# FFN input products: high weights meet both halves of the tokens in one 512-column matmul, and the halves of a bank are added on reading

## The chip, the cores and the metric

The kernel runs on one core of one Trainium2 chip. The metric is the device time of one execution in microseconds. The profile has a span (first to last recorded instruction) a little below that time. TensorE is called PE, its weight loads PEld, VectorE DVE, ScalarE ACT, GpSimd POOL, and the queue that issues the loads SP.

## The reference, cut to what matters

A first block (mLSTM, differential attention, a mixture of 32 experts) is followed by two layers. Each layer has a gated feed-forward network (FFN) before and another after its mixer, so there are four FFNs. 256 tokens, model width 1024, inner width `D_FF` = 2816:

```python
def swiglu(x, w_in, w_out):
    a, b = jnp.split(x @ w_in, 2, axis=-1)
    return (jax.nn.silu(a) * b) @ w_out

for l in range(DEPTH_2):      # two layers
    x = x + 0.5 * rmsnorm_2(swiglu(rmsnorm_2(x, ffn1_pre_g_2), w_ffn1_in_2[l], w_ffn1_out_2[l]), ...)
    ...                       # the mixer
    x = x + 0.5 * rmsnorm_2(swiglu(rmsnorm_2(x, ffn2_pre_g_2[l]), w_ffn2_in_2[l], w_ffn2_out_2[l]), ffn2_post_g_2[l])
```

All inputs are float32. The kernel computes most products by splitting both operands: x = x_hi + x_lo and w = w_hi + w_lo, where the hi part is the value rounded to the type fp32r and lo is the rest in the same type. The product is w_hi·x_hi + w_hi·x_lo + w_lo·x_hi; the term w_lo·x_lo is dropped.

## The kernel before, in words

Layout. Activations of an FFN input are held transposed, as 8 blocks (`KT`) of 128 model rows by 256 tokens (`T`). A weight unit is 128 x 2048 floats, 1 MB. A unit of the input matrix holds, for 8 blocks of 128 model rows, 256 columns: 128 of the gate half (a) and the 128 of the other half (b) that belong to them. There are 22 such units (`FT`) in an FFN, called in.0 to in.21. The output matrix has 11 units, out.0 to out.10.

Loading. SP loads units in their order into a ring of 6 slots (`load_units`, L489). The load into a slot waits until the unit six places earlier has been given back, which for an input unit is the moment its product is complete in its bank.

Splitting. For each unit but the first two of an FFN (`WHOLE_UNITS` = 2, multiplied unsplit at L1530), ACT rounds the unit into one of four hi buffers (`unit_hi`, L1487, `m.whi_r`), and DVE subtracts and writes the lo part into the ring slot itself (`unit_lo`, L1494). A hi buffer can be written again when the unit four places earlier has been given back. The tokens are split once for each FFN: `m.hT_r` is hi, `m.hTlo_r` is lo (L1676, L1742).

Input products. `split_columns` computes one unit into one PSUM bank of 512 columns. Columns 0 to 255 are a for 256 tokens and columns 256 to 511 are b. For each of these two and for each of the 8 blocks it issues three matmuls of 256 columns, in the order w_hi·x_hi, w_hi·x_lo, w_lo·x_hi. That is 48 matmuls for a unit, each with a weight load of its own, 20 units in each FFN.

Reading. In the loop over i, ACT makes the hi part of unit in.(i+3), waits for the bank of in.i and applies Silu to its half a (L1644) into `m.fe[i % 2]`. DVE makes the lo part of in.(i+3), multiplies the Silu result with half b straight from the bank (L1714), rounds it (L1716) and subtracts (L1717), which gives the two parts of the hidden rows (`ffn_hid`).

Output products. For the units out.0 to out.10 PE issues 24 matmuls of 512 columns each (L1603), then the bridge (square sums, root, scaling; L1693 to L1764) leads to the next stage.

Order. Each engine runs its instructions in the order in which they are written; the order is by hand. `LAYER_JOBS` lists all bank uses of a layer in order of PE's work; job number n gets bank n mod 8, and PE may write a bank when the job eight places earlier has been read (`B.claim`). `B.filled` and `B.drained` are the waits for a written and a read bank.

Of the kernel before, what the change touches and what calls it, by code (L numbers as in the profile page):

```python
# [8 lines left out]
P = 128  # L9
T = 256  # L10
TT = T // P
D = 1024
KT = D // P
UNIT = 2048
# [21 lines left out]
FT = FF // P  # L36
# [7 lines left out]
ALU = mybir.AluOpType  # L44
ACT = mybir.ActivationFunctionType
AX = mybir.AxisListType
F32 = mybir.dt.float32
# [5 lines left out]
HI_BUFFERS = AHEAD_UNITS + 1  # L53

FFN_HI_BUFFERS = HI_BUFFERS + 1
# [6 lines left out]
WHOLE_UNITS = 2  # L62
# [21 lines left out]
def place(jobs, banks):  # L84

    where, uses = {}, [0] * banks
    for i, name in enumerate(jobs):
# [41 lines left out]
    "pe": [("xturned", 4)]}  # L129


LAYER_JOBS = ([f"f1.n.{i}" for i in range(4)] + [f"f1.in.{i}" for i in range(FT)]
              + [f"f1.out.{n}.{t}" for n in range(2) for t in range(2)]
              + [f"mx.n.{i}" for i in range(4)]
              + [f"rq.{t}" for t in range(2)] + [f"rk.{t}" for t in range(2)]
# [16 lines left out]
              + [f"f2.n.{i}" for i in range(4)] + [f"f2.in.{i}" for i in range(FT)]  # L152
              + [f"f2.out.{n}.{t}" for n in range(2) for t in range(2)])


# [15 lines left out]


def ffn_units(f):
    return ([(f"{f}.in.{i}", f"{f}.in.{i}") for i in range(FT)]
            + [(f"{f}.out.{i}", None if i < FT // 2 - 1 else f"{f}.out.1.1") for i in range(FT // 2)])


# [194 lines left out]
def split(ap, n):  # L372

    return ap.rearrange("p (n b) -> p n b", n=n)
# [1102 lines left out]
def sofar(f, n):  # L1477

    return n if f == "f2" else 0
# [96 lines left out]
def ffn_tensor(pe, m, ps, B, U, F, f):  # L1576

    units = ffn_unit_names(f)
    split_units = ffn_split_names(f)
    jobs = [f"{f}.in.{i}" for i in range(WHOLE_UNITS)]  # L1580

    turn_half(pe, B, ps, m, F, f, 0)
    B.claim(pe, jobs[0])
    whole_half(pe, B, U, ps, m, jobs[0], units[0], 0,
               [F.at(("whole", "whole_act")[i % 2], FFN_BEFORE[f] + i // 2 + 1) for i in range(4)])
    turn_half(pe, B, ps, m, F, f, 1)
    B.claim(pe, jobs[1])
    whole_half(pe, B, U, ps, m, jobs[1], units[1], 0)
    whole_half(pe, B, U, ps, m, jobs[0], units[0], 1, [B.drained(f"{f}.n.{i}") for i in range(4)])
    whole_half(pe, B, U, ps, m, jobs[1], units[1], 1)  # L1590
    pe.wait_ge(*F.at("x_lo", FFN_BEFORE[f] + TT))
    for i in range(WHOLE_UNITS, FT):
        job = f"{f}.in.{i}"
        B.claim(pe, job)
        parts = unit_parts(pe, m, U, F, f, split_units, i - WHOLE_UNITS, m.whi_r, KT)
        split_columns(pe, B, ps, job, parts, (m.hT_r, m.hTlo_r))

    def out_matmuls(parts, kk, n, t):
        job = f"{f}.out.{n}.{t}"
        turns = passes_of([x[:, kk, t * P:(t + 1) * P] for x in (m.hid_r, m.hidlo_r)],  # L1600
                          [w[:, kk % 2, n * 512:(n + 1) * 512] for w in parts])
        for q, (x, w) in enumerate(turns):
            mm = pe.matmul(ps[B.bank(job)][:], x, w, start=kk + q == 0, stop=kk == FT - 1 and q == 2)  # L1603
        return mm

    for n in range(2):
        for t in range(TT):
            B.claim(pe, f"{f}.out.{n}.{t}")
    held_from = FT // 2 - HELD_UNITS
    for i in range(held_from):  # L1610
        parts = unit_parts(pe, m, U, F, f, split_units, FT + i - WHOLE_UNITS, m.whi_r, 2)
        for kk in (2 * i, 2 * i + 1):
            pe.wait_ge(*F.at("ffn_hid", sofar(f, FT) + kk + 1))
            for n in range(2):
                for t in range(TT):
                    mm = out_matmuls(parts, kk, n, t)
        mm.then_inc(U.parts_sem, 1)

    held = [unit_parts(pe, m, U, F, f, split_units, FT + i - WHOLE_UNITS, m.whi_r, 2) for i in range(held_from, FT // 2)]
    pe.wait_ge(*F.at("ffn_hid", sofar(f, FT) + FT))  # L1620
    for t in range(TT):
        for n in range(2):
            for i in range(held_from, FT // 2):
                for kk in (2 * i, 2 * i + 1):
                    mm = out_matmuls(held[i - held_from], kk, n, t)
                if (t, n) == (1, 1) and i < FT // 2 - 1:
                    mm.then_inc(U.parts_sem, 1)
            mm.then_inc(B.full(f"{f}.out.{n}.{t}"), 1)


def ffn_scalar(act, step, m, ps, B, U, F, f, gain, next_unit, next_columns):
    units = ffn_split_names(f)
    ffn_columns_scalar(act, m, ps, B, F, f, gain, 1)
    ffn_parts_scalar(act, m, B, F, f)
    unit_hi(act, m, U, F, units, 1, m.whi_r)
    for i in range(FT):
        if i:
            unit_hi(act, m, U, F, units, i + 1, m.whi_r)
        job, e = f"{f}.in.{i}", m.fe[i % 2]
        act.wait_ge(*B.filled(job))  # L1640
        if i >= 2:
            act.wait_ge(*F.at("ffn_hid", sofar(f, FT) + i - 1))

        act.activation(e, ps[B.bank(job)][:, 0:T], ACT.Silu).then_inc(F["ffn_silu"], 1)  # L1644
# [21 lines left out]
def ffn_parts_scalar(act, m, B, F, f):  # L1666

    for t in range(TT):
        tokens = slice(t * P, (t + 1) * P)
        if t == 0:  # L1670
            act.wait_ge(*F.at("whole", FFN_BEFORE[f] + 2))
            act.wait_ge(*F.at("whole_act", FFN_BEFORE[f] + 2))
        else:
            for i in range(4):
                act.wait_ge(*B.drained(f"{f}.n.{i}"))
        act.activation(m.hT_r[:, :, tokens], m.hfull[:, :, tokens], ACT.Copy).then_inc(F["x_hi"], 1)  # L1676


OUT_ORDER = {"f1": ((0, 0), (1, 0), (0, 1), (1, 1)), "mx": ((0, 0), (0, 1), (1, 0), (1, 1)),
# [23 lines left out]
def ffn_vector(dve, step, m, ps, B, U, F, f, gain, post, next_unit, next_columns, post_landed=None):  # L1703
# [4 lines left out]
    for i in range(FT):  # L1708
        if i:
            unit_lo(dve, m, U, F, f, units, i + 1, m.whi_r)  # L1710
        job = f"{f}.in.{i}"
        bank, e = ps[B.bank(job)], m.fe[i % 2]
        dve.wait_ge(*F.at("ffn_silu", sofar(f, FT) + i + 1))
        dve.tensor_tensor(e, e, bank[:, T:2 * T], ALU.mult).then_inc(B.free(job), 1)  # L1714
        dve.wait_ge(*B.drained(job))
# [21 lines left out]
def ffn_parts_vector(dve, m, F, f):  # L1737

    for t in range(TT):
        tokens = slice(t * P, (t + 1) * P)  # L1740
        dve.wait_ge(*F.at("x_hi", FFN_BEFORE[f] + t + 1))
        dve.tensor_tensor(m.hTlo_r[:, :, tokens], m.hfull[:, :, tokens], m.hT_r[:, :, tokens].bitcast(F32),  # L1742
                          ALU.subtract).then_inc(F["x_lo"], 1)


def bridge_vector(dve, m, ps, B, F, f, post, weight, next_columns):
# [534 lines left out]
def mix_vector(dve, step, m, ps, B, U, F, next_unit, next_columns):  # L2281
# [242 lines left out]
    for j in range(NEXT_UNITS["mx"]):  # L2524
# [8 lines left out]
             for n, k in (("ss", 2), ("rstd", 2), ("xn", 2), ("pss", 4), ("prstd", 2), ("x", 2))}  # L2533
# [3 lines left out]
             "a_max": 2, "a_sink": 2, "a_sink_exp": 2, "a_exp": 32, "ap": 2, "ssd_y": 8, "ysum": 8})  # L2537
LAYER_PER.update({"unit_hi": SPLITS, "unit_lo": SPLITS, "mx.hi": 8, "mx.cols": 8, "turned": 12,
                  "whole": 4, "whole_act": 4, "x_hi": 4, "x_lo": 4, "end_hi": 3, "end_lo": 3, "cs_copies": 3,
                  "sum_hi": 4, "sum_lo": 4, "ffn_hid": 2 * FT, "ffn_silu": 2 * FT})  # L2540

LAYER_BEFORE = {f"f2.{n}": 2 for n in ("pss", "prstd", "x", "ss", "rstd", "xn")}

DVE_STEPS, ACT_STEPS, POOL_STEPS = 109, 2, 19


def lay_out(sb, both):

    m = type("Views", (), {})()
# [18 lines left out]
    with both(F32R) as sb_f32r:  # L2568
        rows_r = sb_f32r("rows_parts", TT * D)
        hT_r, ring_r, area_r = (sb_f32r("columns_parts", KT * T), sb_f32r("ring_parts", SLOTS * UNIT),  # L2570
                                sb_f32r("work_parts", 2 * FT * T + KT * T + FFN_HI_BUFFERS * UNIT))
# [81 lines left out]
    W = Memory(area)  # L2653
    R = Memory(area_r)
    shared_r = [R.take(UNIT) for _ in range(HI_BUFFERS)]
    m.hid_r, m.hidlo_r, m.hTlo_r = split(R.take(FT * T), FT), split(R.take(FT * T), FT), split(R.take(KT * T), KT)
# [422 lines left out]
```

## Time and profile before

| | before |
|---|---|
| median of 3 runs | 2196.34 us (2195.5 to 2198.22) |
| the profiled execution | 2194.24 us, its span 2192.5 us |
| PE, PEld busy | 92 %, 74 % of the span |
| DVE, ACT busy | 48 %, 33 % |
| the four stretches of input products (in.2 to in.21) | 4 x 115.19 us, 960 matmuls each |
| the four stretches of output products | 4 x 59.88 us, 264 matmuls each |

How to read it. A matmul's recorded duration contains its way through the array, and the next one starts before it ends, so the pace of PE is the distance from start to start, or a stretch divided by its matmuls. The chain of work that ended last is followed back from the last instruction: at each step to what released it, or to the instruction before it on its engine. A line of the page such as L1516 can be a helper's line that several callers share: L1516 stands in `split_columns`, which the FFNs, the mixer and the first block use.

### The profile page before, as it was taken

Reading aid. Unit: us, or ns where it says so; the run is one execution under the profiler, and the core shown is the slowest. Engines: PE = TensorE matmul, PEld = TensorE weight load, DVE = VectorE, ACT = ScalarE, POOL = GpSimd, SP = SyncE. Lnnn points to the kernel's source line nnn. Section 1 sums busy time; section 2 is a strip of 40 time slices with the busy share of each in tenths; the row PEclk is TensorE's granted clock in tenths of the full one; section 3 lists DMA queues with packets and bytes.
Section 4 is the critical chain, followed back from the end, with each engine's and each line's share of the span. In section 5 each row is a group of like instructions: output and inputs, shape, how many; then the busy total and the mean of one; then the engine's idle time right before and its main releaser. Section 6 shows DMA issues by size and latency. Waiting matters only on the chain.

```text
span 2192.5 us, 30798 instructions
## 1 busy us (share of the span) xinstructions
PE 2010.1 (92%) x13110; PEld 1632.0 (74%) x13110; DVE 1056.5 (48%) x1327; ACT 727.6 (33%) x964; POOL 50.4 (2%) x99
## 2 busy tenths in 40 slices
PE   8988777676779999999999999999999999999998
PEld 7973221112169978987799999899879888898997
DVE  5751110011154646637566555465475465665653
ACT  5521000000043444333443433434344333534332
POOL 0010000000000000000000000000000000001000
PEclk9989777778799999999999999999999999999999
DMA  6568999999983654523344555445545333354552
GB/s 271 195 248 336 421 420 421 421 421 421 421 330 138 231 183 177 180 99 113 115 173 173 187 182 192 167 151 215 193 168 192 116 116 124 128 191 176 190 178 94
DMA packets 66900, 486.10 MB, mean 222 GB/s; under 512 B 7424, under 2 KB 7424, under 8 KB 8544
## 3 DMA queue, kind: packets, MB, share of 16 engines
q1 hardware_dynamic: 65632, 476.25, 56.7%
q0 software_dynamic: 1152, 8.16, 1.0%
q8 instruction: 91, 1.49, 0.3%
q14 instruction: 25, 0.20, 0.0%
HBM read 483.33 MB, written 1.05 MB: 221 GB/s over the span
## 4 chain that ended last, share of the span: by engine, by line
PE 78%; DMA 10%; SPq 6%; DVE 2%; ACT 2%; issue 1%; POOL 0%; DVEq 0%; ACTq 0%; POOLq 0%
PE bank L1516 36%; PE bank L1603 11%; PE bank L456 10%; DMA work<-in_w_experts 9%; PE bank L1816 8%; SPq L1416 6%; PE bank L1530 3%; PE bank L1344 1%; PE bank L1374 1%; PE bank L1067 1%; PE bank L1397 1%; PE bank L2046 1%; ACT rows L2188 1%; PE bank L1916 0%; PE bank L1943 0%
## 5 line engine op out<-in xcount | busy, mean ns | idle before, releaser
L1494 DVE TENSOR_TENSOR ring_parts<-ring,work_parts 128x2048 fp32r<-128x2048 f32 x200 | 458.1, 2292 | 307.6 <-ACT work_parts L1487 307.2
L1516 PE MATMUL bank<-work_parts 128*128 128x256 f32 x2240 | 581.2, 283 | 0.0
L1487 ACT ACTIVATE work_parts<-ring 128x2048 fp32r<-128x2048 f32 x200 | 382.1, 1912 | 270.9 <-PE bank L1603 120.7
L1516 PE MATMUL bank<-columns_parts,work_parts 128*128 128x256 f32 x1472 | 419.1, 285 | 2.5 <-DVE rows_parts L675 1.9
L1516 PE MATMUL bank<-columns_parts,ring_parts 128*128 128x256 f32 x1472 | 417.8, 284 | 0.0
L1516 PEld LDWEIGHTS bank<-work_parts 128*128 128x128 f32 x2240 | 411.6, 192 | 0.1
L1516 PEld LDWEIGHTS bank<-columns_parts,work_parts 128*128 128x128 f32 x1472 | 283.6, 193 | 3.7 <-DVE ring_parts L664 2.3
L1516 PEld LDWEIGHTS bank<-columns_parts,ring_parts 128*128 128x128 f32 x1472 | 283.4, 193 | 0.0
L1603 PE MATMUL bank<-work_parts 128*128 128x512 f32 x704 | 217.4, 389 | 0.0
L1374 PE MATMUL bank<-work 128*32 128x512 f32 x640 | 126.1, 885 | 61.8 <-DMA work<-in_w_experts 61.8
L1516 PE MATMUL bank<-rows_parts,work_parts 128*128 128x256 f32 x640 | 182.5, 285 | 0.0
L456 PE MATMUL bank<-columns,ring 128*128 128x256 f32 x768 | 168.6, 380 | 0.0
L456 PEld LDWEIGHTS bank<-columns,ring 128*128 128x128 f32 x768 | 145.1, 190 | 21.8 <-issue 2.2
L1603 PEld LDWEIGHTS bank<-work_parts 128*128 128x128 f32 x704 | 132.2, 188 | 27.4
L1374 PEld LDWEIGHTS bank<-work 128*32 128x32 f32 x640 | 15.9, 128 | 167.4 <-DMA work<-in_w_experts 161.5
L1603 PE MATMUL bank<-ring_parts,work_parts 128*128 128x512 f32 x352 | 137.0, 389 | 0.0
L1516 PE MATMUL bank<-rows_parts,ring_parts 128*128 128x256 f32 x448 | 126.8, 283 | 0.0
L1516 PEld LDWEIGHTS bank<-rows_parts,work_parts 128*128 128x128 f32 x640 | 123.7, 193 | 1.7 <-issue 1.6
L1644 ACT ACTIVATE work<-bank 128x256 f32<-128x256 f32 x88 | 33.6, 382 | 266.1 <-PE bank L1516 252.1
L1301 DVE TENSOR_TENSOR work<-work,bank 128x512 f32<-128x512 f32 x8 | 5.5, 690 | 230.1 <-PE bank L1374 230.1
L1816 PE MATMUL bank<-work_parts 128*128 128x512 f32 x320 | 116.1, 394 | 0.0
L1397 PE MATMUL bank<-work 128*32 128x512 f32 x448 | 70.5, 719 | 38.0 <-DMA work<-in_w_experts 32.5
(368 smaller groups left out, 2437.7 us busy)
## 6 DMA issues: line engine op xcount, KB each, us to landing
ring<-in_w_layers SPq DMA_DIRECT2D x242, 1024.0 KB, 4.8
work<-in_w_experts SPq DMA_DIRECT2D x136, 1024.0 KB, 26.8
ring<-in_w_experts SPq DMA_DIRECT2D x48, 1024.0 KB, 26.7
ring<-in_w_first SPq DMA_DIRECT2D x16, 1024.0 KB, 4.9
columns<-in_w_experts SPq DMA_DIRECT2D x8, 1024.0 KB, 26.5
work<-in_post POOLq DMA_DIRECT2D x3, 1024.0 KB, 5.0
work<-in_second POOLq DMA_DIRECT2D x1, 2944.0 KB, 11.6
work<-in_first SPq DMA_DIRECT2D x1, 1805.5 KB, 11.4
```

What stands on the lines that cost most here:

```text
L456: mm = pe.matmul(ps[B.bank(job)][:, c * T:(c + 1) * T], w[:, k, c * P:(c + 1) * P], moving[:, k, :], start=k == 0, stop=k == KT - 1)
L1067: mm = pe.matmul(ps[B.bank(f"out.{n}.{t}")][:], x, w, start=kk + q == 0, stop=kk == KT - 1 and q == 2)
L1374: mm = pe.matmul(ps[bank][rows_of(e), :], m.hc[:, k, rows_of(e)], w[:, e, :], start=k == 0, stop=k == KT - 1)
L1397: mm = pe.matmul(ps[DOWN + n][rows_of(e), :], m.hidT[:, f * P + e * CAP:f * P + (e + 1) * CAP], w[:, e, :], start=f == 0, stop=f == 3)
L1416: sp.dma_start(m.expert_slots[slot_of(u)], experts[quad, u]).then_inc(landed[slot_of(u)], 16)
L1487: act.activation(his[j % len(his)], m.ring[U.slot(names[j])], ACT.Copy).then_inc(F["unit_hi"], 1)
L1494: dve.tensor_tensor(m.ring_r[slot], m.ring[slot], his[j % len(his)].bitcast(F32), ALU.subtract).then_inc(F["unit_lo"], 1)
L1516: mm = pe.matmul(out, w, x, start=k + n == 0, stop=k == KT - 1 and n == 2)
L1530: mm = pe.matmul(out, w[:, k, c * P:(c + 1) * P], m.hfull[:, k, t * P:(t + 1) * P], start=k == 0, stop=k == KT - 1)
L1603: mm = pe.matmul(ps[B.bank(job)][:], x, w, start=kk + q == 0, stop=kk == FT - 1 and q == 2)
L1644: act.activation(e, ps[B.bank(job)][:, 0:T], ACT.Silu).then_inc(F["ffn_silu"], 1)
L1816: mm = pe.matmul(ps[B.bank(job)][:], x, w, start=kk + n == 0, stop=kk == KT - 1 and n == 2)
```

## The change

Tokens. `m.hT_r` and `m.hTlo_r` give way to one tile `m.both_r`, 8 blocks of 512 columns: 256 of x_hi, then 256 of x_lo. The place for it comes from the third hi buffer, which moves to the tile `hT_r`; the work area keeps its size and the number of hi buffers stays four.

PE. `wide_columns` takes the place of `split_columns` for in.2 to in.21. A unit now has two jobs with a bank each, .a and .b. For each of the 8 blocks there is one matmul of 512 columns with w_hi over x_hi and x_lo, and one of 256 columns with w_lo over x_hi into columns 0 to 255. Columns 0 to 255 so hold w_hi·x_hi + w_lo·x_hi, columns 256 to 511 hold w_hi·x_lo. In the last block the two are issued in the other order. 32 matmuls instead of 48.

Reading. For each of the two banks ACT copies columns 256 to 511 out (a into `e`, b into the unused rows tile `m.xn`), and DVE adds columns 0 to 255 to it. Silu is applied to `e` in place after DVE's addition. DVE then multiplies the two, and goes on as before.

Order on ACT in one turn of the loop: hi part of in.(i+3), copy a, wait for DVE's addition of a, Silu, wait for bank b, copy b. On DVE: lo part of in.(i+3), addition a, addition b, multiplication, rounding, subtraction. in.0 and in.1 are read as before.

```diff
+def wide_columns(pe, B, ps, jobs, parts, both):
+    for c, job in enumerate(jobs):
+        B.claim(pe, job)
+        bank = ps[B.bank(job)]
+        for k in range(KT):
+            hi, lo = [w[:, k, c * P:(c + 1) * P] for w in parts]
+            if k < KT - 1:
+                pe.matmul(bank[:], hi, both[:, k, :], start=k == 0, stop=False)
+                pe.matmul(bank[:, 0:T], lo, both[:, k, 0:T], start=False, stop=False)
+            else:
+                pe.matmul(bank[:, 0:T], lo, both[:, k, 0:T], start=False, stop=False)
+                pe.matmul(bank[:], hi, both[:, k, :], start=False, stop=True).then_inc(B.full(job), 1)
...
     for i in range(WHOLE_UNITS, FT):
-        job = f"{f}.in.{i}"
-        B.claim(pe, job)
         parts = unit_parts(pe, m, U, F, f, split_units, i - WHOLE_UNITS, m.whi_r, KT)
-        split_columns(pe, B, ps, job, parts, (m.hT_r, m.hTlo_r))
+        wide_columns(pe, B, ps, [f"{f}.in.{i}.{n}" for n in "ab"], parts, m.both_r)
...
# ffn_scalar, in the loop over i, after unit_hi of in.(i+3); i < 2 as before
+            act.wait_ge(*F.at("ffn_hid", sofar(f, FT) + i - 1))
+            for n, out in (("a", e), ("b", m.xn[:, i % 2, 0:T])):
+                job = f"{f}.in.{i}.{n}"
+                act.wait_ge(*B.filled(job))
+                act.activation(out, ps[B.bank(job)][:, T:2 * T], ACT.Copy).then_inc(F["ffn_half"], 1)
+                if n == "a":
+                    act.wait_ge(*B.drained(job))
+                    act.activation(e, e, ACT.Silu).then_inc(F["ffn_silu"], 1)
...
# ffn_vector, in the loop over i, after unit_lo of in.(i+3); i < 2 as before
+            u = m.xn[:, i % 2, 0:T]
+            for k, (n, out) in enumerate((("a", e), ("b", u))):
+                job = f"{f}.in.{i}.{n}"
+                dve.wait_ge(*F.at("ffn_half", sofar(f, 2 * (FT - WHOLE_UNITS)) + 2 * (i - WHOLE_UNITS) + k + 1))
+                dve.tensor_tensor(out, out, ps[B.bank(job)][:, 0:T], ALU.add).then_inc(B.free(job), 1)
+            dve.wait_ge(*B.drained(f"{f}.in.{i}.b"))
+            dve.wait_ge(*F.at("ffn_silu", sofar(f, FT) + i + 1))
+            step(dve.tensor_tensor(e, e, u, ALU.mult))
         step(dve.tensor_copy(m.hid_r[:, i, :], e))
...
-    m.whi_r = [shared_r[0], shared_r[1], R.take(UNIT), shared_r[2]]
+    m.whi_r = [shared_r[0], shared_r[1], hT_r, shared_r[2]]
```

The bank list gets `f.in.i.a` and `f.in.i.b` for i from 2, 20 more jobs in each FFN, and a unit is given back when its bank .b is full.

## Rows read from the trace of the kernel before

**Rows 1.** The page's busy time, share and instruction count of each engine:

```profile
PE 2010.1 (92%) x13110; PEld 1632.0 (74%) x13110; DVE 1056.5 (48%) x1327; ACT 727.6 (33%) x964; POOL 50.4 (2%) x99
```

**Rows 2.** The chain that ended last: start us, us, what; around all four FFNs:

```profile
639.98 2.79 PE bank L1530 x25
642.77 115.19 PE bank L1516 x960
757.96 59.88 PE bank L1603 x264
...
1228.92 115.19 PE bank L1516 x960
1344.11 59.88 PE bank L1603 x264
...
1423.17 115.19 PE bank L1516 x960
1538.36 59.88 PE bank L1603 x264
...
2009.84 115.20 PE bank L1516 x960
2125.04 59.88 PE bank L1603 x264
```

**Rows 3.** Busy time by stretch, input then output products of the first FFN:

```profile
core 0: us, PE busy (x) PEld busy (x) DVE busy (x) ACT busy (x) POOL busy (x), PEclk, DMA share, GB/s
643.00:757.50 114.50, 114.50 (x957) 114.50 (x956) 68.42 (x81) 43.75 (x40) 0.00 (x0) 1.00 0.50 186
758.50:817.00 58.50, 58.50 (x260) 48.45 (x259) 26.55 (x16) 21.77 (x17) 1.75 (x4) 1.00 0.50 180
```

**Rows 4.** Timeline of PE (start us, us, what) where 256 columns pass to 512:

```profile
757.55 0.28 PE L1516 MATMUL bank<-work_parts 128*128 128x256 f32 x1
757.67 0.28 PE L1516 MATMUL bank<-columns_parts,ring_parts 128*128 128x256 f32 x1
757.79 0.40 PE L1603 MATMUL bank<-work_parts 128*128 128x512 f32 x1
758.03 0.40 PE L1603 MATMUL bank<-ring_parts,work_parts 128*128 128x512 f32 x1
```

**Rows 5.** The same view at the mixer, where 512 columns pass to 256:

```profile
889.52 0.39 PE L1816 MATMUL bank<-work_parts 128*128 128x512 f32 x1
889.74 0.28 PE L1516 MATMUL bank<-rows_parts,work_parts 128*128 128x256 f32 x1
889.86 0.28 PE L1516 MATMUL bank<-work_parts 128*128 128x256 f32 x1
```

**Rows 6.** Timeline of ACT, one turn of the loop over input units:

```profile
660.08 0.38 ACT L1644 ACTIVATE work<-bank 128x256 f32<-128x256 f32 x1 [3.57 <-PE bank L1516]
660.36 1.91 ACT L1487 ACTIVATE work_parts<-ring 128x2048 fp32r<-128x2048 f32 x1
```

**Rows 7.** Timeline of DVE, an early turn and the turn of rows 6:

```profile
641.45 2.29 DVE L1494 TENSOR_TENSOR ring_parts<-ring,work_parts 128x2048 fp32r<-128x2048 f32 x1 [0.59 <-ACT work_parts L1487]
643.66 0.41 DVE L1714 TENSOR_TENSOR work<-work,bank 128x256 f32<-128x256 f32 x1
...
660.49 0.42 DVE L1714 TENSOR_TENSOR work<-work,bank 128x256 f32<-128x256 f32 x1 [1.67 <-ACT work L1644]
660.95 0.29 DVE L1716 CAST work_parts<-work 128x256 fp32r<-128x256 f32 x1
661.27 0.42 DVE L1717 TENSOR_TENSOR work_parts<-work,work_parts 128x256 fp32r<-128x256 f32 x1
662.29 2.29 DVE L1494 TENSOR_TENSOR ring_parts<-ring,work_parts 128x2048 fp32r<-128x2048 f32 x1 [0.59 <-ACT work_parts L1487]
```

**Rows 8.** Timeline in the mixer, a hand-over from DVE to ACT:

```profile
1028.75 0.18 DVE L2442 TENSOR_SCALAR work<-work 128x16 f32<-128x16 f32 x1
1028.96 0.40 ACT L2188 ACTIVATE rows<-rows,work 128x128 f32<-128x128 f32 x1 [4.18 <-DVE work L2442]
```

**Rows 9.** The instructions of L1644, durations min/median/max in ns:

```profile
L1644 ACT ACTIVATE work<-bank x88: 360/384/387, 639.2 to 2125.1; 128x256 f32<-128x256 f32 x88
L1644 ACT ACT_TABLE_LOAD  x2: 1283/1283/1283, 1222.7 to 2003.6; - x2
```

**Rows 10.** The page's DMA issues: what, times, KB each, us to landing:

```profile
ring<-in_w_layers SPq DMA_DIRECT2D x242, 1024.0 KB, 4.8
```

More of the change, by code:

```diff
@@ L129, with ffn_in_jobs @@
     "pe": [("xturned", 4)]}
-LAYER_JOBS = ([f"f1.n.{i}" for i in range(4)] + [f"f1.in.{i}" for i in range(FT)]
+def ffn_in_jobs(f):
+    return [f"{f}.in.{i}" for i in range(WHOLE_UNITS)] + [f"{f}.in.{i}.{n}" for i in range(WHOLE_UNITS, FT) for n in "ab"]
+LAYER_JOBS = ([f"f1.n.{i}" for i in range(4)] + ffn_in_jobs("f1")
               + [f"f1.out.{n}.{t}" for n in range(2) for t in range(2)]
@@ L151 @@
               + [f"mx.out.{n}.{t}" for n in range(2) for t in range(2)]
-              + [f"f2.n.{i}" for i in range(4)] + [f"f2.in.{i}" for i in range(FT)]
+              + [f"f2.n.{i}" for i in range(4)] + ffn_in_jobs("f2")
               + [f"f2.out.{n}.{t}" for n in range(2) for t in range(2)])
@@ L173, in ffn_units @@
 def ffn_units(f):
-    return ([(f"{f}.in.{i}", f"{f}.in.{i}") for i in range(FT)]
+    return ([(f"{f}.in.{i}", f"{f}.in.{i}" if i < WHOLE_UNITS else f"{f}.in.{i}.b") for i in range(FT)]
             + [(f"{f}.out.{i}", None if i < FT // 2 - 1 else f"{f}.out.1.1") for i in range(FT // 2)])
@@ L1638, in ffn_scalar @@
             unit_hi(act, m, U, F, units, i + 1, m.whi_r)
-        job, e = f"{f}.in.{i}", m.fe[i % 2]
-        act.wait_ge(*B.filled(job))
-        if i >= 2:
-            act.wait_ge(*F.at("ffn_hid", sofar(f, FT) + i - 1))
-        act.activation(e, ps[B.bank(job)][:, 0:T], ACT.Silu).then_inc(F["ffn_silu"], 1)
+        e = m.fe[i % 2]
+        if i < WHOLE_UNITS:
+            job = f"{f}.in.{i}"
+            act.wait_ge(*B.filled(job))
+            act.activation(e, ps[B.bank(job)][:, 0:T], ACT.Silu).then_inc(F["ffn_silu"], 1)
+        else:
+            act.wait_ge(*F.at("ffn_hid", sofar(f, FT) + i - 1))
+            for n, out in (("a", e), ("b", m.xn[:, i % 2, 0:T])):
+                job = f"{f}.in.{i}.{n}"
+                act.wait_ge(*B.filled(job))
+                act.activation(out, ps[B.bank(job)][:, T:2 * T], ACT.Copy).then_inc(F["ffn_half"], 1)
+                if n == "a":
+                    act.wait_ge(*B.drained(job))
+                    act.activation(e, e, ACT.Silu).then_inc(F["ffn_silu"], 1)
     for j in range(FT + 1, len(units)):
@@ L1675, in ffn_parts_scalar @@
                 act.wait_ge(*B.drained(f"{f}.n.{i}"))
-        act.activation(m.hT_r[:, :, tokens], m.hfull[:, :, tokens], ACT.Copy).then_inc(F["x_hi"], 1)
+        act.activation(m.both_r[:, :, tokens], m.hfull[:, :, tokens], ACT.Copy).then_inc(F["x_hi"], 1)
 OUT_ORDER = {"f1": ((0, 0), (1, 0), (0, 1), (1, 1)), "mx": ((0, 0), (0, 1), (1, 0), (1, 1)),
@@ L1710, in ffn_vector @@
             unit_lo(dve, m, U, F, f, units, i + 1, m.whi_r)
[L1711 to L1715, printed above, removed]
+        e = m.fe[i % 2]
+        if i < WHOLE_UNITS:
+            job = f"{f}.in.{i}"
+            dve.wait_ge(*F.at("ffn_silu", sofar(f, FT) + i + 1))
+            dve.tensor_tensor(e, e, ps[B.bank(job)][:, T:2 * T], ALU.mult).then_inc(B.free(job), 1)
+            dve.wait_ge(*B.drained(job))
+        else:
+            u = m.xn[:, i % 2, 0:T]
[4 more added lines that the diff above has]
+            dve.wait_ge(*B.drained(f"{f}.in.{i}.b"))
+            dve.wait_ge(*F.at("ffn_silu", sofar(f, FT) + i + 1))
+            step(dve.tensor_tensor(e, e, u, ALU.mult))
         step(dve.tensor_copy(m.hid_r[:, i, :], e))
@@ L1741, in ffn_parts_vector @@
         dve.wait_ge(*F.at("x_hi", FFN_BEFORE[f] + t + 1))
[L1742 to L1743 removed]
+        dve.tensor_tensor(m.both_r[:, :, T + t * P:T + (t + 1) * P], m.hfull[:, :, tokens],
+                          m.both_r[:, :, tokens].bitcast(F32), ALU.subtract).then_inc(F["x_lo"], 1)
 def bridge_vector(dve, m, ps, B, F, f, post, weight, next_columns):
@@ L2655, in lay_out @@
     shared_r = [R.take(UNIT) for _ in range(HI_BUFFERS)]
-    m.hid_r, m.hidlo_r, m.hTlo_r = split(R.take(FT * T), FT), split(R.take(FT * T), FT), split(R.take(KT * T), KT)
-    m.whi_r = [shared_r[0], shared_r[1], R.take(UNIT), shared_r[2]]
+    m.hid_r, m.hidlo_r, m.both_r = split(R.take(FT * T), FT), split(R.take(FT * T), FT), split(R.take(KT * 2 * T), KT)
+    m.whi_r = [shared_r[0], shared_r[1], hT_r, shared_r[2]]
     W.at = R.at
```

6 lines of the change are left out of this document (3 added, 3 removed).

## The prediction

> **What bounds the kernel now.** I read the page's engine shares first: PE is busy 92 % of the span, no other compute engine over half [rows 1]. A busy share doesn't say that a stage waits for PE, so the chain that ended last comes second. In all four FFNs it lies on PE without a break: 960 matmuls of L1516 in 115.19 us, then 264 of L1603 in 59.88 us [rows 2]. The reader should see that nothing stands between these pieces, no wait for DVE, ACT or a load. So an FFN's time is PE's pace times its matmuls. Third come the stretches: PE's granted clock is 1.00, the level of 2.4 GHz, both where it streams 256 columns and where it streams 512; DVE is busy 68.42 us of 114.5 in the first, ACT 43.75 [rows 3].
>
> From the chain the pace follows. 256 columns: 115.19 / 960 = 120.0 ns. 512 columns: 59.88 / 264 = 226.8 ns. Streaming alone takes 256 / 2.4 = 106.7 ns and 512 / 2.4 = 213.3 ns. What is left is 13.3 ns in the one case and 13.5 ns in the other. This is the number that decides the case: the rest does not grow with the columns, it is paid once for each matmul with its weight load.
>
> **Term 1, PE.** A unit streams 48 x 256 = 12288 columns before and 16 x 512 + 16 x 256 = 12288 after. The stream is the same. What goes is 16 matmuls, with their loads, of 48. Before: 48 x 120.0 = 5760 ns. After: 16 x 226.8 + 16 x 120.0 = 5549 ns. The unit gets 211 ns shorter, an FFN (20 units) 4.22 us, the four FFNs 16.9 us. Each stretch of 115.19 us should become 111.0 us with 640 matmuls.
>
> This takes for the alternating pair the sum of the two paces, 346.8 ns. No stretch of before alternates; two borders show one crossing each. From 256 to 512 the starts are 757.67, 757.79, 758.03: 0.12 then 0.24 [rows 4]. From 512 to 256: 889.52, 889.74, 889.86, so 0.22 then 0.12 [rows 5]. The first length rules the distance to the next, and neither crossing shows a price of its own within the 0.01 us of the view. Bounds for the pair: at worst 360 ns, three times 120, where the merging saves nothing; at best 320 ns, where both rests vanish under the other's stream. I take 346.8 because it is what each length does in 264 and 960 repetitions, and the crossings agree.
>
> Here a rule of the Trainium skill speaks against the size of the gain. "TensorE: Matmul & The Clock Gate", section "Back-to-back issue gap", gives the distance of two matmuls with the clock up as columns / 2.4 plus 2.5 ns. By it, 16 matmuls less are 40 ns for a unit and 3.2 us in all. The rows have 120.0 ns where the rule gives 109.2, and 226.8 where it gives 215.8, so the measured rest decides, and the sum doesn't use the rule.
>
> **Term 2, the reading of the banks.** It lies on ACT and DVE, beside PE. I count a turn from rows. ACT before: hi part 1.91 us and Silu 0.38 [rows 6]. After, two copies are added; each reads 256 columns of a bank as the Silu did, 0.38. Silu now reads SBUF: no row has exactly this. The 128-column activation from SBUF at the mixer took 0.40 [rows 8], and the bank form took 0.36 to 0.387 [rows 9]; I take 0.38 and 0.40 as the far end. ACT: 1.91 + 3 x 0.38 = 3.05 us of a unit's 5.55. DVE: lo 2.29, two additions and a multiplication at 0.42, cast 0.29, subtraction 0.42 [rows 7]: 4.26 us. Neither is the bound by its sum.
>
> The new wait matters more than the sums. Silu on ACT now waits for DVE's addition of a, and that addition stands behind the lo part in DVE's queue; behind Silu stand copy b and the next hi part, and for that waits the next lo part. This is a ring, and I add up its starts: hi to lo 660.36 to 662.29, 1.93; lo to the DVE instruction behind it 641.45 to 643.66, 2.21; addition a with its hand-over 0.42 + 0.03 (DVE to ACT: 1028.75 + 0.18 to 1028.96, 0.03) = 0.45; Silu to copy b 0.28 and copy b to hi 0.28, from 660.08 to 660.36. Sum 5.15 us [rows 6 to 8]. PE needs 5.55 us for a unit, so the ring has 0.40 us to spare and PE stays the bound.
>
> If the ring were longer, there is a stock of parts made ahead. Before, in the turn of in.4, the hi part of in.8 starts at 660.36 [rows 6], and PE starts in.8 at 642.77 + 6 x 5.76 = 677.3. After: in.4.b is full at 642.77 + 3 x 5.549 = 659.42; copy b 0.03 later, hi part at 659.73, lo part 661.66 to 663.95, in.8 begins at 642.77 + 6 x 5.549 = 676.06. The parts are ready 12.1 us ahead, where before they were ready at 664.58, 12.7 us ahead. DVE's tail fits too: addition b 659.86, multiplication 660.3, cast 660.8, subtraction 661.1 to 661.5, just ahead of the lo part. The term costs 0. Without this cover it would cost what the second rival gives.
>
> **Edits with one answer.** The banks: 8 jobs of reserve are now 4 units instead of 8, some 22 us, and a bank is read about 1 us after it is full (Silu at 660.08 and L1714 done at 660.91 before; additions about 0.4 later after) [rows 6, 7]; cost 0. The bank numbers of later stages move by four places, their order doesn't. SP: a slot is given back when bank .b is full, again the end of the unit, and a load needs 4.8 us [rows 10] where about three units, 16.6 us, pass until its hi part is made; cost 0. The split of the tokens writes the same elements to another tile and is done before PE leaves L1530. Output units wait for hidden rows long finished, and the last wait for in.21 lies behind nine output units of 24 x 226.8 ns. No POOL instruction is moved.
>
> **Sum.** Against the profiled execution: 2194.24 - 16.9 = 2177.4 us. The median of the runs shown lies 2.1 above it; 2196.34 - 16.9 = 2179.4 us, which I give.
>
> **The rivals.**
> First, the gain stays out because alternating lengths don't keep the paces, or because the rest belongs to something that doesn't leave with the matmul. At 360 ns for a pair the time is 2196.3; with only a small part of the rest leaving, about 2193. Against it: two lengths have the same rest, and both crossings are plain. The clock rule's gap above lands here too: 3.2 us, 2193.1. Chance 0.05.
>
> Second, slower: the ring of ACT and DVE becomes the bound. Its place is the wait of Silu for addition a. It is harmless up to a ring of 5.55 us. Above that the stock of 12.1 us is eaten over 18 turns (in.6 to out.2), so PE stalls from 5.55 + 12.1 / 18 = 6.22 us on, and the change breaks even where the stall is 4.2 us an FFN: 5.55 + 16.3 / 18 = 6.46 us. A mechanism with a price is a table load at each turn from Copy to Silu and back: 2 x 1.28 us [rows 9] makes the ring 7.71, the stall 18 x 2.16 - 12.1 = 26.8 us an FFN, 107 in all, and the time 2196.3 - 16.9 + 107 = 2287 us. Against it: Silu and the rounding copy alternate already in 88 turns, and only 2 loads are there. Chance 0.03.
>
> Third, more gain than forecast: the 256-column pass is bound by its weight load and not by its stream, and with a third fewer loads both hide. PEld is busy 114.50 of 114.50 us with 256 columns and only 48.45 of 58.50 with 512 [rows 3], which speaks for it. At 320 ns a pair the unit takes 5120 ns, 0.64 us less, 51 us in all, 2145 us. Against it: at 512 columns the loads have room, and the rest is 13.5 ns all the same. Chance 0.02.
>
> **How the numbers follow.** The forecast has 0.90. Its own spread is that of the runs (2195.5 to 2198.22, so -0.8 to +1.9) and the size of the rest in a pair: 3 ns a pair more or less would be 3 x 16 x 80 = 3.8 us. I take 2176 to 2183.5. No more than 2 in 10 lies outside, so the range need not reach to the rivals. What a measurement can tell from no change is about 0.2 %, 4.4 us. Faster: the forecast and the third rival, 0.92. Within 0.2 %: the first, 0.05. Slower: the second, 0.03.
>
> **What would show it.** Right: four stretches on PE of 111.0 us with 640 matmuls, starts 0.227 and 0.120 apart, the clock at 1.00, output stretches still 59.88; ACT waiting for PE ahead of copy b; DVE's lo part starting about 5.55 us after the one before. Wrong: a pair at 0.36 (first rival), PE waiting for the lo parts L1494 late in a stretch or table loads on ACT in the loop (second), a pair below 0.34 (third). The prediction fails most simply if the rest of 13.3 ns is not paid for each matmul.

## The result, and the profile after

| | before | changed |
|---|---|---|
| median of 5 runs each | 2196.34 us (2193.62 to 2198.22) | 2186.25 us (2182.25 to 2190.24) |
| ratio, 95 % interval | | 0.9958 (0.9942 to 0.9974) |
| the profiled execution | 2194.24 us, span 2192.5 | 2190.24 us, span 2188.4 |
| one stretch of input products | 115.27 or 115.28 us, 960 matmuls | 112.80 to 112.89 us, 640 matmuls |

The change gains 9.2 us by the ratio (5.7 to 12.7), where 16.9 was forecast. 2186.25 us lies above the range of 2176.0 to 2183.5.

From here on a stretch is counted from the first start of in.2 to the first start of out.0, which reads 0.08 us more than the pieces of the chain in [rows 2]: the first start distance of a stretch is 0.08 us over the usual one, in every kernel here. By the two paces it should have been 110.97 us, in this count 111.05. The expectations further down are in the count without the 0.08 us.

The page of the changed kernel, its engine shares (answering to [rows 1]):

```profile
PE 2004.8 (92%) x11830; PEld 1565.3 (72%) x11830; DVE 1118.6 (51%) x1487; ACT 787.0 (36%) x1124; POOL 50.1 (2%) x99
```

PE has 1280 matmuls and as many weight loads less, DVE and ACT 160 instructions each more, as the change says. The chain that ended last around the first FFN (start us, us, what; answering to [rows 2]). The input products stand in it as hundreds of single matmuls, since they now have four lines; their ends are the pieces before and behind:

```profile
633.02 10.72 PE bank L1551 x96
...
756.47 59.86 PE bank L1622 x264
```

633.02 + 10.72 = 643.74 to 756.47 is 112.73 us of input products, against 115.19, and the output products are unchanged. Who waited for whom in this stretch (engine line waited for: us in total, times, longest us):

```profile
ACT work L1671 <- DVE work L1749: 38.0, 19, 2.4
DVE rows L1749 <- ACT rows L1668: 18.1, 18, 1.2
DVE ring_parts L1499 <- ACT work_parts L1492: 10.6, 2, 10.4
ACT work_parts L1492 <- DMA ring<-in_w_layers: 10.2, 1, 10.2
ACT work L1668 <- PE bank L1538: 6.8, 10, 0.7
ACT rows L1668 <- PE bank L1538: 3.3, 10, 0.3
```

No line has PE as the one that waits. The new wait is there and long in sum (Silu, L1671, for DVE's addition, L1749: 2.0 us each time), but behind it ACT still waits for PE (L1668). So the reading is covered, and what is missing is in PE's own pace. The timeline of PE shows it (start us, us, engine line op):

```profile
665.00 0.40 PE L1534 MATMUL bank<-work_parts 128*128 128x512 f32 x1
665.23 0.28 PE L1535 MATMUL bank<-work_parts,ring_parts 128*128 128x256 f32 x1
665.35 0.40 PE L1534 MATMUL bank<-work_parts 128*128 128x512 f32 x1
665.59 0.28 PE L1535 MATMUL bank<-work_parts,ring_parts 128*128 128x256 f32 x1
...
667.12 0.40 PE L1534 MATMUL bank<-work_parts 128*128 128x512 f32 x1
667.36 0.28 PE L1535 MATMUL bank<-work_parts,ring_parts 128*128 128x256 f32 x1
```

A 256-column matmul starts 0.23 or 0.24 us after the 512-column one, by turns, instead of 0.227. In nanoseconds the starts in a settled job are 232, 118, 241, 120, 236, 113 apart and then begin again: 1060 ns for three pairs, 353.3 a pair instead of 346.8. The stretch is 112.81 - 111.05 = 1.76 us longer than the sum of the paces. All four together are 451.3 us where 444.2 was forecast: 7.1 us.

In the profiled execution the span fell by 4.1 us only, though the stretches are 9.8 us shorter. The other 5.7 us lie outside: the first stretch begins 1.0 us later, from the end of one stretch to the start of the next it takes 2.7 us more around the first mixer and 2.3 around the second, and elsewhere 0.3 less. Two rows of the chain at the same place in the first mixer, first of the kernel before, then of the changed one:

```profile
1037.33 7.10 PE bank L456 x32
```

```profile
1036.10 8.43 PE bank L461 x32
```

The same 32 matmuls take 1.33 us more. The stretches around them, first before, then changed (busy us and counts of PE, PEld, DVE, ACT, POOL, then PEclk, DMA share, GB/s):

```profile
1036.20:1044.40 8.20, 8.20 (x41) 7.04 (x42) 4.90 (x8) 1.16 (x1) 0.00 (x0) 1.00 0.01 2
```

```profile
1034.60:1044.90 10.30, 10.26 (x43) 8.39 (x44) 4.94 (x8) 1.20 (x1) 0.00 (x0) 0.83 0.00 0
```

The granted clock is 0.83 instead of 1.00, that is, part of the stretch at 1.2 GHz. Ahead of it PE has gaps while it waits for the softmax of the mixer, in both kernels. Before, the clock stayed up in this execution; after, it fell. The changed kernel was profiled a second time (g12_changed below), and there the same 32 matmuls are back at the time of before:

```profile
1034.19 7.10 PE bank L461 x32
```

So the same kernel has the lower clock at this place in one execution and not in another.

### The profile page after: what moved, and what is told of

It reads as the page before. It is cut to its first block, busy times and chain, and to the rows that moved or that the text cites. A ratio compares the mean times of both kernels' runs of the same rounds, so it can differ in the third digit from the quotient of the medians.

```text
span 2188.4 us, 28638 instructions
## 1 busy us (share of the span) xinstructions
PE 2004.8 (92%) x11830; PEld 1565.3 (72%) x11830; DVE 1118.6 (51%) x1487; ACT 787.0 (36%) x1124; POOL 50.1 (2%) x99
## 3 DMA queue, kind: packets, MB, share of 16 engines
q8 instruction: 81, 1.33, 0.2%
## 4 chain that ended last, share of the span: by engine, by line
PE 79%; DMA 11%; SPq 5%; DVE 2%; ACT 1%; issue 1%; POOL 0%; DVEq 0%; ACTq 0%; POOLq 0%
PE bank L1521 15%; PE bank L1534 12%; PE bank L1622 11%; DMA work<-in_w_experts 11%; PE bank L461 10%; PE bank L1853 8%; PE bank L1535 6%; SPq L1421 5%; PE bank L1551 3%; PE bank L1538 2%; PE bank L1379 1%; PE bank L1349 1%; PE bank L1072 1%; PE bank L1402 1%; PE bank L1537 1%
## 5 line engine op out<-in xcount | busy, mean ns | idle before, releaser
L1499 DVE TENSOR_TENSOR ring_parts<-ring,work_parts 128x2048 fp32r<-128x2048 f32 x168 | 384.7, 2292 | 228.5 <-ACT work_parts L1492 220.3
L1492 ACT ACTIVATE work_parts<-ring 128x2048 fp32r<-128x2048 f32 x168 | 321.0, 1913 | 218.6 <-PE bank L1622 81.0
L1535 PE MATMUL bank<-work_parts,ring_parts 128*128 128x256 f32 x1120 | 314.8, 281 | 0.0
L1534 PE MATMUL bank<-work_parts 128*128 128x512 f32 x840 | 301.6, 398 | 0.0
L1521 PE MATMUL bank<-work_parts 128*128 128x256 f32 x960 | 219.2, 284 | 0.0
L1535 PEld LDWEIGHTS bank<-work_parts,ring_parts 128*128 128x128 f32 x1120 | 212.1, 189 | 6.9
L1534 PEld LDWEIGHTS bank<-work_parts 128*128 128x128 f32 x840 | 158.3, 188 | 32.5
L1521 PEld LDWEIGHTS bank<-work_parts 128*128 128x128 f32 x960 | 166.1, 192 | 0.1
L1622 PE MATMUL bank<-work_parts 128*128 128x512 f32 x512 | 161.7, 390 | 0.0
L1853 PE MATMUL bank<-work_parts 128*128 128x512 f32 x320 | 115.7, 393 | 0.0
L1622 PEld LDWEIGHTS bank<-work_parts 128*128 128x128 f32 x512 | 96.2, 188 | 19.8
L1534 PE MATMUL bank<-work_parts,columns_parts 128*128 128x512 f32 x280 | 100.5, 398 | 0.0
```

The costliest lines, as they stand in the source:

```text
L1492: act.activation(his[j % len(his)], m.ring[U.slot(names[j])], ACT.Copy).then_inc(F["unit_hi"], 1)
L1499: dve.tensor_tensor(m.ring_r[slot], m.ring[slot], his[j % len(his)].bitcast(F32), ALU.subtract).then_inc(F["unit_lo"], 1)
L1521: mm = pe.matmul(out, w, x, start=k + n == 0, stop=k == KT - 1 and n == 2)
L1534: pe.matmul(bank[:], hi, both[:, k, :], start=k == 0, stop=False)
L1535: pe.matmul(bank[:, 0:T], lo, both[:, k, 0:T], start=False, stop=False)
L1853: mm = pe.matmul(ps[B.bank(job)][:], x, w, start=kk + n == 0, stop=kk == KT - 1 and n == 2)
```

## The experiments

All are edits of the changed kernel. Two explanations for the slow pair are put against each other first. Theory A: the price comes from matmuls of two lengths, or weights from two buffers, in turn. Theory B: it comes from what ACT and DVE now read and write beside PE. Where only `wide_columns` is edited, the diff shows its inner loop, and the last matmul of a job signals the bank. The order of additions in a bank changes no term of the sum. The extra of an order is counted against 111.02 us, the shortest stretch in which any run did the same 640 matmuls (512 and 256 strictly by turns, below); that is the two paces, 346.7 ns a pair.

**Undo the merging alone.**

```diff
-                pe.matmul(bank[:], hi, both[:, k, :], start=k == 0, stop=False)
+            pe.matmul(bank[:, 0:T], hi, both[:, k, 0:T], start=k == 0, stop=False)
+            pe.matmul(bank[:, T:2 * T], hi, both[:, k, T:2 * T], start=False, stop=False)
```

> The changed kernel with its two banks and its new reading, but three 256-column passes again instead of one of 512 and one of 256. Undoes the merging alone. Theory A: no change of length, 960 x 120.0 ns = 115.2 us for a stretch, as in the kernel before, so the new reading costs PE nothing. Theory B: above it by the same 1.76 us, 117.0 us.

Measured: 2197.84 us in one run, beside 2198.08 for the kernel before. All four stretches take 115.27 or 115.28 us with 960 matmuls, as before the change to a hundredth. The two banks, the copies, the additions and the later Silu cost PE nothing. Theory B has fallen.

**Equal lengths.**

```diff
-                pe.matmul(bank[:, 0:T], lo, both[:, k, 0:T], start=False, stop=False)
+            mm = pe.matmul(bank[:], lo, both[:, k, :], start=False, stop=k == KT - 1)
```

> The changed kernel, but the lo weights also meet all 512 columns, so all passes are of one length while the weights still come by turns from the hi buffer and the ring (it adds the product of the two low parts, which the reference's split product leaves out here). 640 passes of 512 columns. If lengths in turn are the cause: 640 x 226.8 ns = 145.2 us for a stretch. If weights from two buffers by turns, or ACT and DVE beside PE, are the cause: 5.5 ns more a pair, 145.2 + 1.8 = 146.9 us. The whole time about 4 x 32.4 us above the changed kernel.

Measured: 145.18 to 145.19 us for each stretch, 226.7 to 226.8 ns a matmul, with the lo weights from the ring and the hi weights from their buffers strictly by turns. Weights from two places by turns cost nothing here. Together with the run before, in which equal lengths went to one half of the bank and then the other without a price, this leaves the unequal lengths.

**All 512 first, then all 256.**

```diff
+        for k in range(KT):
+            pe.matmul(bank[:], his[k], both[:, k, :], start=k == 0, stop=False)
+        for k in range(KT):
+            mm = pe.matmul(bank[:, 0:T], los[k], both[:, k, 0:T], start=False, stop=k == KT - 1)
```

> The changed kernel, but in each job the eight 512-column passes come first and the eight 256-column passes after them. Same 640 matmuls in a stretch of input products. In the changed kernel the stretch is 112.73 us: a pair costs 352.3 ns where the sum of the two paces (226.8 + 120.0) is 346.8. Theory A, the price is that of lengths or weight buffers in turn, at each change from 512 to 256 columns and back: only 40 such pairs are left of 320, the stretch falls to 320 x 346.8 ns + 40 x 5.5 ns = 111.2 us, and the time to about 2186.3 - 4 x 1.5 = 2180 us. Theory B, the price comes from what ACT and DVE now read and write beside PE: the stretch stays at 112.7 us and the time at 2186.

Measured: stretches of 111.82 us, median 2184.6, ratio 0.9936 (0.9922 to 0.9949). The stretch got shorter, so theory A has the right place, but it is 111.74 in the count of the expectation and not 111.2: one change there and back costs 0.80 us / 40 jobs = 20 ns and not 5.5. Its chain of work (start us, us, what):

```profile
659.89 0.95 PE bank L1535 x8
660.84 1.84 PE bank L1533 x8
662.68 0.95 PE bank L1535 x8
663.64 1.84 PE bank L1533 x8
```

Eight of 256 take 0.95 us where 8 x 120.0 is 0.96, and eight of 512 take 1.84 where 8 x 226.8 is 1.81. The price is on the side of the 512-column matmuls. Their start distances in a job are 234, 236, 228, 232, 231, 227, 227, 227 ns: they need six to settle. Behind them the 256-column ones begin with 113 and 119 and are then at 120.

**Two and two.**

```diff
+        for q in range(0, KT, 2):
+            for k in (q, q + 1):
+                pe.matmul(bank[:], his[k], both[:, k, :], start=k == 0, stop=False)
+            for k in (q, q + 1):
+                mm = pe.matmul(bank[:, 0:T], los[k], both[:, k, 0:T], start=False, stop=k == KT - 1)
```

> The changed kernel, passes in groups of two: 512, 512, 256, 256. Half the changes of length. Theory A (price at each change): 320 x 346.8 ns + 160 x 5.5 ns = 111.9 us for the stretch, halfway. Theory B (ACT and DVE beside it): 112.7 us as before.

Measured: 2179.41 us in one run; stretches of 111.55 or 111.56 us, shorter than with eight and eight although there are four times the changes. 0.53 us / 160 changes there and back is 3.3 ns. So a price at each change, the same for all, is wrong too.

**Four and four.** As above with `range(0, KT, 4)`.

> The changed kernel with four passes of 512 and then four of 256, twice in a job. Per job the extra above 8 x 346.8 ns is 46 ns with single passes by turns, 12.5 with pairs, 19.5 with eights. If each change of length costs the same, twice the changes of the eights: 39 ns a job, a stretch of 112.5 us. If the extra is a slow settling of the 512-column passes over the first six after a change (in the eights they start 234, 236, 228, 232, 231, 227 ns apart), four of them collect nearly all of it: 30 ns a job, 112.2 us. If fewer changes are simply better up to a point: between 111.5 and 111.8.

Measured: 112.32 to 112.34 us, 16 ns for each change there and back. In the count of the expectation it is 112.25 us, near the settling (112.2) and away from the equal price (112.5). Its chain:

```profile
652.41 0.48 PE bank L1536 x4
652.89 0.93 PE bank L1534 x4
653.82 0.47 PE bank L1536 x4
654.29 0.93 PE bank L1534 x4
```

Four of 512 take 0.93 us where 4 x 226.8 is 0.907. The first four after a change carry most of the settling: 234, 236, 228 and 232 ns in the order eight and eight are 23 ns over four times 226.7, and all eight there are 28 ns over. Two and two seems to cut it short; the distances there are 232 and 231 or 233 and 236 ns, and the 256-column ones behind them 113 and 120 or 116 and 112.

**A whole unit at once.** Both banks are claimed, then 16 of 512 and 16 of 256.

```diff
+    for job in jobs:
+        B.claim(pe, job)
+    for c, job in enumerate(jobs):
+        for k in range(KT):
+            pe.matmul(ps[B.bank(job)][:], parts[0][:, k, c * P:(c + 1) * P], both[:, k, :], start=k == 0, stop=False)
+    for c, job in enumerate(jobs):
+        for k in range(KT):
+            mm = pe.matmul(ps[B.bank(job)][:, 0:T], parts[1][:, k, c * P:(c + 1) * P], both[:, k, 0:T], ...)
```

> Both banks of a unit are claimed first; then 16 passes of 512 columns (8 to each bank), then 16 of 256. One change of length each way for a unit instead of two with the eights. If a change each way costs 19.5 ns together: a unit takes 2 x 2774 + 19.5 = 5568 ns, a stretch 111.35 us, the best of all, and the time 1.4 x 4 = 6 us below the changed kernel, 2180. Bank a is now full only 0.96 us ahead of bank b: if ACT and DVE, which read both at the end of the unit, then become late for the next parts, PE waits for L1494's successor and the stretch is over 112 us.

Measured: stretches of 111.42 or 111.43 us, 20 ns for each change there and back. In the count of the expectation that is 111.35, as expected, so this part holds. Median 2186.01 us (2178.86 to 2188.06), ratio 0.9948 (0.9934 to 0.9963): the 15.4 us of the stretches are not all in the time. The execution at the mean granted clock 0.947 took 2178.86 us, one at 0.944 took 2185.04 and the four at 0.938 to 0.940 took 2185.89 to 2188.06, which points at the clock outside of the stretches. It isn't shown: of the executions of the kernel before beside it, the fastest (2191.67 us) had 0.942 and others at 0.947 took 2193.43 and 2195.74. Whether this order causes the loss is open too.

**Strictly by turns.** The changed kernel without the exchange in the last block, so 512, 256 throughout.

```diff
-            if k < KT - 1:
-                ...
-            else:
-                pe.matmul(bank[:, 0:T], lo, both[:, k, 0:T], start=False, stop=False)
-                pe.matmul(bank[:], hi, both[:, k, :], start=False, stop=True).then_inc(B.full(job), 1)
+            pe.matmul(bank[:], hi, both[:, k, :], start=k == 0, stop=False)
+            mm = pe.matmul(bank[:, 0:T], lo, both[:, k, 0:T], start=False, stop=k == KT - 1)
```

> The changed kernel without the exchange in the last of the eight blocks: 512, 256 by turns throughout, eight changes each way in a job instead of seven. If the extra is paid at each change: 46 x 8 / 7 = 53 ns a job, a stretch of 113.1 us. If the exchange itself is what costs (two 256-column passes in a row, two of 512): less than the 112.8 us of the changed kernel.

Measured: 2184.97 us in one run. Neither expectation was right for the whole, and both numbers came: three stretches took 111.02 us and the fourth 113.14. PE in 111 us from each stretch's start (us, busy and count, PEclk, DMA share, GB/s):

```profile
641.50:752.50 111.00, 111.00 (x643) 1.00 0.52 193
1225.90:1336.90 111.00, 111.00 (x643) 1.00 0.53 193
1417.00:1528.00 111.00, 111.00 (x643) 1.00 0.52 193
2002.40:2113.40 111.00, 111.00 (x631) 1.00 0.54 190
```

The same instructions, the clock at 1.00 in all four, and 12 matmuls less in the last. The first three run at the sum of the two paces, 346.7 ns a pair; this is what the prediction had. Run again:

> 512 and 256 by turns throughout, again. In its one look three stretches took 111.02 us (a pair 346.7 ns, the sum of the two paces) and the fourth 113.14 us (353.5 ns). Theory C: PE has two rhythms for this alternation, and which one it is in is settled when a stretch begins and then kept for its 640 passes. Then each of the four stretches is again near 111.0 or near 113.1 and nothing between, and the median lies between 2197 - 4 x 4.25 = 2180 (all fast) and 2197 - 4 x 2.1 = 2188.5 (all slow). If a cause from outside drives it (loads, ACT, DVE), stretches show values between.

Measured: median 2188.12 us, ratio 0.9963 (0.9949 to 0.9976). The profiled execution:

```profile
641.40:752.40 111.00, 111.00 (x632) 1.00 0.52 190
1227.80:1338.80 111.00, 111.00 (x644) 1.00 0.55 194
1418.90:1529.90 111.00, 111.00 (x632) 1.00 0.52 190
2005.90:2116.90 111.00, 111.00 (x632) 1.00 0.54 190
```

113.14, 111.02, 113.14 and 113.14 us: two values in both runs and nothing between. Theory C holds in these eight stretches: PE has two rhythms for this order, 346.7 and 353.3 ns a pair (113.14 us without the 0.08, over 320), and keeps the one it falls into. In the slow one the starts are 233, 117, 241, 120, 236, 113 ns apart, the pattern of the changed kernel. In the changed kernel's profile the second job of in.2 took 2788 ns in three of the four FFNs and 2821 in the fourth, and every job from in.3 on 2816 to 2822 ns. In its second profile (g12_changed) one stretch began fast in this way and three were slow from in.2 on. So with the exchange in the last block all four stretches that began fast were slow from in.3 on, and with strict turns all four that began fast stayed fast to the end, at 2773 ns a job. That the exchange pushes it over fits with this, in these few stretches. What decides at the start of a stretch is open. The median goes with mostly slow stretches.

**384 columns for the lo pass.** The same in the last block.

```diff
-                pe.matmul(bank[:, 0:T], lo, both[:, k, 0:T], start=False, stop=False)
+                pe.matmul(bank[:, 0:384], lo, both[:, k, 0:384], start=False, stop=False)
```

> The changed kernel, in its own order with the exchange in the last block, but the lo weights meet 384 columns instead of 256 (for half of the tokens this adds the product of the low parts). A pass of 384 columns by itself should take 384 / 2.4 + 13.3 = 173.3 ns, a pair 400.1, a stretch 128.0 us. Theory D: the extra comes because the load of the next weights only just fits under a 256-column pass; under 384 it has 53 ns to spare, and the stretch is 128.0. Theory E: any two unequal lengths by turns pay the extra of 5.5 ns a pair: 129.8 us.

Measured: 132.33 or 132.34 us, above both. A pair takes 233.3 + 180 = 413.3 ns, some 13 more than worked out. Timeline of PE:

```profile
670.36 0.40 PE L1534 MATMUL bank<-work_parts 128*128 128x512 f32 x1
670.60 0.34 PE L1535 MATMUL bank<-work_parts,ring_parts 128*128 128x384 f32 x1
670.78 0.40 PE L1534 MATMUL bank<-work_parts 128*128 128x512 f32 x1
671.01 0.34 PE L1535 MATMUL bank<-work_parts,ring_parts 128*128 128x384 f32 x1
```

0.233 and then 0.180. Theory D, a weight load that hardly fits under a short matmul, has fallen: more room made it dearer. Theory E has fallen in its form of an equal price for any two lengths. Whether the 0.180 is the length's own is asked by eight of 512 and then eight of 384 in each job:

> Eight passes of 512 columns and then eight of 384 in each job (for half of the tokens this adds the product of the low parts). If a 384-column pass by itself takes 384 / 2.4 + 13.3 = 173.3 ns, the start distances inside the eight are 173.3, a job is near 3201 ns plus a settling of 20 ns, the stretch about 128.9 us, and the 13.3 ns a pair seen by turns are the price of taking turns. If 384 columns take 180 ns by themselves, the distances inside the eight are 180, the stretch about 131, and half of that price was the length's own.

Measured: 130.72 us. The two signs of the expectation disagree: the stretch lies near the 131 us of the second case, while the last two of the eight distances are 173 ns as in the first, behind 175, 175, 177, 185, 176, 182. The 512-column distances in the same job are 229, 233, 236, 224, 231, 236, 228, 233 and don't reach 227 at all. So each length is above its own pace for most of the job. That a 384-column matmul takes 173.3 ns by itself rests on those last two distances. If it does, the extra is one of changing, 67 ns for each change there and back.

**On one chip.** The changed kernel and the order two and two, beside the same runs of the kernel before (2197.24 us, 9 runs).

> The changed kernel itself, once more, on the same chip as the next one. Stretches of 112.81 us; ratio to the kernel before 0.9955 by the stretches alone (4 x 2.46 = 9.9 us of 2197).

> The order 512, 512, 256, 256 on the same chip. Stretches of 111.55 us, 5.0 us in all below the changed kernel; ratio to the kernel before 0.9932 by the stretches alone. If the order is only an effect of one chip, both show the same ratio.

Measured: changed 2185.08 us, ratio 0.9947 (0.9933 to 0.9960); two and two 2181.56 us, ratio 0.9929 (0.9915 to 0.9942). The same order had been timed on another chip:

> The kernel with passes 512, 512, 256, 256 again, now timed. Its one look gave stretches of 111.55 us and 2179.4 us. If the order of the passes is what was lost, its stretches are 1.25 us shorter than the changed kernel's, 5 us in all, and the median comes to 2186.25 - 5 = 2181 us, against about 2197 before. If the order gives nothing lasting: 2186.

Measured: 2182.07 us, ratio 0.9932 (0.9919 to 0.9945). Stretches 112.80 to 112.89 us in the one kernel, 111.55 to 111.57 in the other. The medians are 3.5 us apart where the stretches say 5.2. The two profiled executions have it even the other way, spans of 2183.1 us for the changed kernel and 2184.1 for two and two, because outside of the stretches the second took 6.2 us more. The intervals overlap, so that two and two beats the changed kernel is shown by the stretches and only made likely by the whole time. Both beat the kernel before.

| order of passes | stretch, us | extra for a change there and back, ns | ratio to before |
|---|---|---|---|
| 512, 256, exchange in the last block (changed) | 112.8 | | 0.9958, 0.9947 |
| 512, 256 strictly | 111.02 or 113.14 | 0 or 6.6 | 0.9963 |
| two and two | 111.55 | 3.3 | 0.9932, 0.9929 |
| four and four | 112.33 | 16 | one run |
| eight and eight | 111.82 | 20 | 0.9936 |
| sixteen and sixteen | 111.43 | 20 | 0.9948 |

**The clock in the mixer.** No run changes it on purpose, but repeated profiles of one kernel tell. The span less its four stretches is 2188.4 - 451.3 = 1737.1 us in the changed kernel's first profile and 2183.1 - 451.5 = 1731.7 in its second, as low as the 1731.4 of the kernel before. For two and two it is 1731.4, 1733.9 and 1737.9 us in three profiles. All fifteen profiles have 1731.4 to 1739.5 us there. It goes with the granted clock: from the first in.2 to the end PE has the level of 1.2 GHz for 21 to 26 us in the five profiles below 1733.7 us, and for 28 to 39 us in the ten above. So the 5.7 us that the profiled pair lost outside of the stretches is of the size by which executions of one kernel differ, and the medians don't show it: 10.1 us between them, 9.8 us in the stretches. Whether the change makes the lower clock come more often can't be told from one profile of the kernel before.

## Why the prediction missed

**Right.** What bounds the kernel: PE's pace in an unbroken chain, and a cut there reaches the time (the stretches of eight and eight are 13.8 us shorter, its ratio says 14.1). The rest of 13.3 ns that leaves with each matmul: the fast rhythm runs at 346.7 ns a pair, to 0.1 ns the sum of the two paces. With the lower rest of 2.5 ns in the section "Back-to-back issue gap" of the Trainium skill's page "TensorE: Matmul & The Clock Gate" the gain would have been 3.2 us; 9.2 to 15.6 us were measured, so the trace's number was the one to use. The reading of the banks at zero: without the merging the time and the stretches are those of before. The ring of ACT and DVE came out near its working: Silu from SBUF took 0.418 us, just above my far end of 0.40, the addition of a started 2.21 us behind the lo part, and the hi parts follow each other 5.64 us apart (649.62, 655.26, 660.90 in the changed kernel), which is PE's time for a unit and not the ring's. In each such turn ACT is idle for 0.34 us ahead of copy b, waiting for PE, so the ring alone would take 5.30 us where the prediction added up 5.15.

**Wrong: the pair in term 1.** "I take 346.8 because it is what each length does in 264 and 960 repetitions, and the crossings agree." The pair took 352.3 ns on average. 320 pairs, four times, are 7.1 us of the 16.9. That the lengths add up was worked out from two stretches in which nothing changes. The only rows with a change were read as "neither crossing shows a price", and this is the error. In [rows 4] the first 512-column matmul is followed after 0.24 us, not 0.227. The start distances there, in the trace of the kernel before, are 236, 228, 233, 231, 226, 227 ns, the settling found later in eight and eight; in [rows 5] they are 114 and 119 and then 120. Together this is some +21 and -7 ns for a change there and back, and it stood in the trace. It shows that changing has a price. It doesn't give the price by turns, which came out as 0 or 6.6 ns. A view in hundredths of a microsecond hides it from one distance, but not from a sum: the view of before shows

```profile
757.79 0.40 PE L1603 MATMUL bank<-work_parts 128*128 128x512 f32 x1
...
759.41 0.39 PE L1603 MATMUL bank<-ring_parts,work_parts 128*128 128x512 f32 x1
```

which is 1.62 us for seven matmuls, where 7 x 0.2268 is 1.59.

**Wrong: the range.** The bounds of the pair were 320 and 360 ns, and the measured value lies between them. The range took 3 ns a pair up and down, for which no row was given. From the upper bound of the pair it would have reached to 2196. An alternation that no row of the trace shows is an unknown cost and should have carried its bounds into the range.

**The rivals.** The first had the right mechanism, lengths by turns that don't keep their paces, at 0.05, with a price of 360 ns; it came with 5.5 of its 13.2 ns. The second (ACT and DVE) and the third (load-bound at 256 columns) did not come. The second's 2287 us adds up to 2286.4. Against the third also speaks that 384 columns, with more room for a load, didn't lose the extra.

## What to carry to other kernels

The pace of a matmul shape is measured among its like. Before a stretch of equal matmuls is turned into a mix of two lengths, look at the borders between lengths in the trace and add up the first six or eight start distances behind each, and let the bounds of the mix into the range. Where a mix is wanted, its order is a free choice worth one experiment: here short groups of equal length (two and two) were steady over twelve stretches and close to the sum of the paces. A merging that saves matmuls with the same stationary operand did pay here: up to 13.3 ns for each, 7.7 ns in the changed kernel's own order, with the reading of the second bank half covered.

## What the runs showed of the hardware that was not expected

PE can stay in one of two rhythms for the same instructions: 346.7 or 353.3 ns for a pair of 512 and 256 columns, kept for 640 matmuls, at a granted clock of 1.00 in both. After a change from 256 to 512 columns the distances settle over six matmuls (234, 236, 228, 232, 231, 227 ns). With 384 columns the extra is larger, some 13 ns a pair by turns, and eight matmuls were not enough to settle 512 columns behind 384. All this is described and not explained: the cause inside PE is open, and so is what chooses the rhythm. The fixed rest of 13.3 ns appears at 256 and 512 columns alike once a length has settled (120.0 and 226.7 ns), and the last two distances at 384 columns (173 ns) agree.
